# Input projection by pairs of column tiles with seven half-size fp32 products

### What does this kernel compute?

```python
h = rmsnorm(x, lp["norm1_g"]) * (1 + sc1) + sh1
proj = h @ lp["w_in"]
y_r, new_shift, new_wkv = rwkv7_group(proj[..., :RWKV_PROJ], shift0, wkv0, lp)
y_g, new_gla = gla_group(proj[..., RWKV_PROJ:], gla0, lp)
...
# rwkv7_group
ps = p + (xx - p) * lp["mu_shift"]
r, k, v, dw, da, dg = jnp.split(
    ps, [W, 2 * W, 3 * W, 3 * W + DECAY_LORA, 3 * W + DECAY_LORA + AAA_LORA], axis=-1)
...
# gla_group
q, k, v, dgt, og = jnp.split(p, [KW, 2 * KW, 2 * KW + GW, 2 * KW + GW + GLA_GATE_RANK], axis=-1)
log_alpha = jax.nn.log_sigmoid(
    (dgt @ lp["w_gla_gate_up"] + lp["b_gla_gate"]).astype(jnp.float32)) / GLA_TAU
```

### What does the change do?

Two column tiles (A11 A12 and A21 A22 by halves of the contraction) are taken together with the two halves of the tokens. Seven products of half the contraction and half the tokens replace eight, by the form of Strassen and Winograd. Sums of weights are made by GpSimd for each pair, differences of the input once by VectorE. Three groups of two banks hold the products; in each a second product accumulates on the first, and ScalarE or VectorE reads the group between the two. VectorE adds the parts up in the rows. Several buffers become one, the four v tiles of GLA move from behind the four rounds into them, and the order of VectorE's and GpSimd's work changes with that. The filler goes from 17 to 34 products.

```diff
+        W2 = sb("w_pair", [P, 2, 2, KT, P])
+        w_dg = sb("w_dg", [P, KT, 32])
+        S1, S2, S4 = [sb(n, [P, HALF_K, P]) for n in ("S1", "S2", "S4")]
+        T1, T2, T4 = [sb(n, [P, HALF_K, TH]) for n in ("T1", "T2", "T4")]
+        B11, B21, B22 = hT[:, 0:HALF_K, 0:TH], hT[:, HALF_K:KT, 0:TH], hT[:, HALF_K:KT, TH:T]
+        B12 = T3 = hT[:, 0:HALF_K, TH:T]
...
+        PAIRS = []
+        for j in range(NJ):
+            PAIRS += [(j * P, RW + j * P), (v0 + j * P, 2 * RW + j * P)]
+        for p in range(2):
+            PAIRS += [(q0 + p * P, k0 + p * P), (g0 + (2 * p + 1) * P, g0 + 2 * p * P)]
+        QK, GG = [2 * NJ, 2 * NJ + 2], [2 * NJ + 1, 2 * NJ + 3]
...
+            A11, A12, A21, A22 = [[W2[:, u, t, HALF_K * h:HALF_K * h + HALF_K, :] for u in range(2)] for t, h in ((0, 0), (0, 1), (1, 0), (1, 1))]
+            def sums(i):
+                u = i % 2
+                pool.wait_ge(sg(f"pair{i % 2}_loaded"), 32 * (i // 2 + 1))
+                need(pool, sg("P5_done"), i)
+                G_.tensor_tensor(S1[:, :, :], A21[u], A22[u], ALU.add).then_inc(sg("S1_made"), 1)
+                need(pool, sg("P6_done"), i)
+                pool.wait_ge(sg("S1_made"), i + 1)
+                G_.tensor_tensor(S2[:, :, :], S1[:, :, :], A11[u], ALU.subtract).then_inc(sg("S2_made"), 1)
+                G_.tensor_tensor(A21[u], A11[u], A21[u], ALU.subtract).then_inc(sg("S3_made"), 1)
+            def last_sum(i):
+                need(pool, sg("P3_done"), i)
+                pool.wait_ge(sg("S2_made"), i + 1)
+                G_.tensor_tensor(S4[:, :, :], A12[i % 2], S2[:, :, :], ALU.subtract).then_inc(sg("S4_made"), 1)
...
-            def project(dst, w):
-                for i, (lo, hi) in enumerate(CHUNKS):
-                    for q in range(KT):
-                        mm = pe.matmul(out_of(dst, i), w[:, q, :], hT[:, q, lo:hi], start=q == 0, stop=q == KT - 1)
-                return mm
...
+            def product(g, w, tokens, begins):
+                for h in range(2):
+                    for q in range(HALF_K):
+                        mm = pe.matmul(banks[:, 512 * (2 * g + h):512 * (2 * g + h) + CH], w[:, q, :], tokens[:, q, CH * h:CH * h + CH],
+                                       start=begins and q == 0, stop=q == HALF_K - 1, skip_group_check=not begins)
+                return mm
+            def pair(i, before_P1=(), before_P6=()):
+                w = W2[:, i % 2]
+                first, second = slice(0, HALF_K), slice(HALF_K, KT)
+                pe.wait_ge(sg(f"pair{i % 2}_loaded"), 32 * (i // 2 + 1))
+                need(pe, sg("C11_kept"), i)
+                for name, value in before_P1:
+                    pe.wait_ge(sg(name), value)
+                product(P1_BANKS, w[:, 0, first, :], B11, True).then_inc(sg("P1_done"), 1)
+                pe.wait_ge(sg("S2_made"), i + 1)
+                if i == 0:
+                    pe.wait_ge(sg("T_made"), 2)
+                need(pe, sg("C21_made"), i)
+                for name, value in before_P6:
+                    pe.wait_ge(sg(name), value)
+                product(P6_BANKS, S2, T2, True).then_inc(sg("P6_done"), 1)
+                pe.wait_ge(sg("S1_kept"), i + 1)
+                product(P1_BANKS, w[:, 0, second, :], B21, False).then_inc(sg("P2_done"), 1)
+                pe.wait_ge(sg("S3_made"), i + 1)
+                if i == 0:
+                    pe.wait_ge(sg("T_made"), 4)
+                pe.wait_ge(sg("U2_made"), i + 1)
+                product(P6_BANKS, w[:, 1, first, :], T3, False).then_inc(sg("P7_done"), 1)
+                need(pe, sg("C12_made"), i)
+                product(P5_BANKS, S1, T1, True).then_inc(sg("P5_done"), 1)
+                pe.wait_ge(sg("U3_made"), i + 1)
+                product(P6_BANKS, w[:, 1, second, :], T4, False).then_inc(sg("P4_done"), 1)
+                pe.wait_ge(sg("S4_made"), i + 1)
+                pe.wait_ge(sg("C22_made"), i + 1)
+                product(P5_BANKS, S4, B22, False).then_inc(sg("P3_done"), 1)
...
+                at = slice(CH * (n % 2), CH * (n % 2) + CH)
+                for s in range(4):
                     for r in range(4):
-                        mm = pe.matmul(banks[32 * r:32 * r + 32, 512 * (A + i):512 * (A + i) + hi - lo], W["k"][:, 2 * r + s, 0:32],
-                                       hT[:, 2 * r + s, lo:hi], start=s == 0, stop=s == 1)
-            mm.then_inc(sg("k_done"), 1)
-            mod_turn(NJ - 1, 2)
-            pe.wait_ge(sg("bonus_used"), NJ)
+                        q = 2 * r + s % 2
+                        to = banks[32 * r:32 * r + 32, 512 * n:512 * n + CH]
+                        twice = n >= 2 and q < HALF_K
+                        if s >= 2 and not twice:
+                            continue
+                        tokens = (B11 if n < 2 or s < 2 else T1)[:, q, at] if q < HALF_K else (B21 if n < 2 else B22)[:, q - HALF_K, at]
+                        mm = pe.matmul(to, w_dg[:, q, :], tokens, start=s == 0, stop=s == (3 if twice else 1))
+            mm.then_inc(sg("dg_done"), 1)
...
+            pair(GG[0], (("dg_made", 1),), (("z_read", 2),))
+            pe.wait_ge(sg("C21_made"), GG[0] + 1)
+            pe.wait_ge(sg("C12_made"), GG[0] + 1)
             gate_rank(1)
-            gla("q1", A, ("made_A", NJ + 2))
-            gla("k1", B, ("z_read", 4))
-            gla("ga1", A, ("made_R", NJ + 2))
-            gla("gb1", B, ("made_K", NJ + 2))
-            gla("vb1", A, ("made_W", NJ + 2))
+            pair(QK[1], (), (("z_read", 4),))
+            pair(GG[1])
             pe.wait_ge(sg("ada_added"), PIECES)
-            keep_running(pe, mod_bank, c["ident"], 17)
+            keep_running(pe, mod_bank, c["ident"], 34)
...
+            def keep_first(i, *waits):
+                act.wait_ge(sg("P1_done"), i + 1)
+                for name, value in waits:
+                    need(act, sg(name), value)
+                nc.scalar.copy(first_half(tile_rows(i)[1]), two_banks(P1_BANKS)).then_inc(sg("S1_kept"), 1)
...
+            def sigmoid(name, dst, src, count):
+                nc.scalar.activation(dst, src, ACT.Exp, scale=-1.0).then_inc(sg(name + "_exp"), 1)
+                act.wait_ge(sg(name + "_exp"), count)
+                nc.scalar.activation(dst, dst, ACT.Ln, bias=1.0).then_inc(sg(name + "_log"), 1)
+                act.wait_ge(sg(name + "_log"), count)
+                nc.scalar.activation(dst, dst, ACT.Exp, scale=-1.0).then_inc(sg(name + "_sig"), 1)
...
+            V.tensor_tensor(T1[:, :, :], B12, B11, ALU.subtract).then_inc(sg("T_made"), 1)
+            dve.wait_ge(sg("T_made"), 1)
+            V.tensor_tensor(T2[:, :, :], B22, T1[:, :, :], ALU.subtract).then_inc(sg("T_made"), 1)
+            dve.wait_ge(sg("T_made"), 2)
+            V.tensor_tensor(T4[:, :, :], B21, T2[:, :, :], ALU.subtract).then_inc(sg("T_made"), 1)
...
+            V.tensor_tensor(T3, B22, B12, ALU.subtract).then_inc(sg("T_made"), 1)
...
+            def take_U2(i, *waits):
+                dve.wait_ge(sg("S1_kept"), i + 1)
+                dve.wait_ge(sg("P6_done"), i + 1)
+                for name, value in waits:
+                    need(dve, sg(name), value)
+                rows = tile_rows(i)
+                V.tensor_tensor(second_half(rows[0]), first_half(rows[1]), two_banks(P6_BANKS), ALU.add).then_inc(sg("U2_made"), 1)
+            def take_U3(i):
+                dve.wait_ge(sg("P7_done"), i + 1)
+                rows = tile_rows(i)
+                V.tensor_tensor(second_half(rows[1]), first_half(rows[1]), two_banks(P6_BANKS), ALU.add).then_inc(sg("U3_made"), 1)
+            def take_C22(i):
+                dve.wait_ge(sg("P5_done"), i + 1)
+                dve.wait_ge(sg("U3_made"), i + 1)
+                to = second_half(tile_rows(i)[1])
+                V.tensor_tensor(to, to, two_banks(P5_BANKS), ALU.add).then_inc(sg("C22_made"), 1)
+            def take_C21(i):
+                dve.wait_ge(sg("P4_done"), i + 1)
+                to = first_half(tile_rows(i)[1])
+                V.tensor_tensor(to, to, two_banks(P6_BANKS), ALU.add).then_inc(sg("C21_made"), 1)
+            def take_C12(i):
+                dve.wait_ge(sg("P3_done"), i + 1)
+                dve.wait_ge(sg("U2_made"), i + 1)
+                to = second_half(tile_rows(i)[0])
+                V.tensor_tensor(to, to, two_banks(P5_BANKS), ALU.add).then_inc(sg("C12_made"), 1)
...
+                i = 2 * j
+                if j:
+                    gated(j - 1)
+                take_U2(i)
+                if j:
+                    scaled(j - 1)
+                take_U3(i)
+                take_C22(i)
+                take_C21(i)
+                complete(i, 1)
+                if j == 0:
+                    dve.wait_ge(sg("lora_made"), 3)
                 need(dve, sg("k_squared"), j)
-                token_mix("k", mix["k"], col("mu", j + 4), "k_mixed", bass.ds(4 + j, 1), 3 * j + 1)
-                dve.wait_ge(sg("k_mixed"), 2 * j + 2)
```

(220 more changed lines are left out.)

335 lines of the change are left out of this document (148 added, 187 removed).

### What did one profiled run look like?

One profiled execution on the slowest core, in us unless ns is written; L12 is line 12 of the kernel. 1 busy time (PEld: TensorE's weight loads), 2 busy tenths in 40 slices (PEclk: granted clock), 3 DMA queues, 4 the chain that ended last, 5 costly groups with the idle time before them and its releaser, 6 DMA issues. The chain is left out here.

```text
span 1448.9 us, 24081 instructions
## 1 busy us (share of the span) xinstructions
PE 1361.8 (94%) x9861; PEld 968.1 (67%) x9861; DVE 473.5 (33%) x914; ACT 362.5 (25%) x733; POOL 225.3 (16%) x509
## 2 busy tenths in 40 slices
PE   5999999999999888999999999589999999999984
PEld 4566666656666767667766776278887787877841
DVE  4245556450021224445544454350000010000028
ACT  6331422320111232334333442101111111111113
POOL 4101111113000213331233110010000000000043
PEclk9999999999999999999999999789999999999998
DMA  9425365353223584234323411199689988898663
GB/s 357 123 89 199 121 219 196 96 191 99 74 76 79 134 255 115 79 85 124 104 79 85 128 49 45 37 376 396 248 307 376 398 327 322 296 361 319 229 256 137
DMA packets 194440, 274.76 MB, mean 190 GB/s; under 512 B 44224, under 2 KB 114942, under 8 KB 194328
## 3 DMA queue, kind: packets, MB, share of 16 engines
q1 hardware_dynamic: 170168, 223.13, 46.0%
q0 software_dynamic: 12176, 39.29, 7.0%
q10 hardware_dynamic: 11984, 10.76, 2.2%
HBM read 215.60 MB, written 57.54 MB: 189 GB/s over the span
## 5 line engine op out<-in xcount | busy, mean ns | idle before, releaser
L2695 PEld LDWEIGHTS banks<-moe_xT,moe_shared 128*128 128x128 f32 x2048 | 259.5, 191 | 10.5 <-issue 7.8
L2695 PE MATMUL banks<-moe_xT,moe_shared 128*128 128x128 f32 (+4 forms) x2048 | 262.4, 290 | 2.2 <-DMA moe_shared<-w_expert_up 1.4
L1522 PE MATMUL banks<-mixer_w_out,mixer_yT 128*128 128x512 f32 x256 | 119.7, 612 | 3.2 <-DVE mixer_yT L2134 3.2
L747 PE MATMUL banks<-xT,w_v 128*128 128x352 f32 (+1 forms) x384 | 118.7, 469 | 1.9 <-ACT sig_w L910 1.9
L747 PE MATMUL banks<-xT,w_k 128*128 128x352 f32 (+1 forms) x384 | 118.4, 468 | 0.0
L747 PE MATMUL banks<-xT,w_r 128*128 128x352 f32 (+1 forms) x384 | 118.3, 468 | 0.0
L2726 PE MATMUL banks<-moe_shared,moe_hid 128*128 128x512 f32 x256 | 112.5, 592 | 0.0
L747 PEld LDWEIGHTS banks<-xT,w_v 128*128 128x128 f32 x384 | 72.5, 190 | 45.7 <-issue 2.9
L747 PEld LDWEIGHTS banks<-xT,w_r 128*128 128x128 f32 x384 | 73.0, 190 | 44.1
L747 PEld LDWEIGHTS banks<-xT,w_k 128*128 128x128 f32 x384 | 72.9, 190 | 43.9
L3057 DVE TENSOR_TENSOR moe_hid<-moe_sil,banks 128x256 f32<-128x256 f32 (+4 forms) x16 | 7.4, 461 | 243.7 <-PE banks L2695 243.7
(11 more groups left out here) (508 smaller groups left out, 1935.7 us busy)
## 6 DMA issues: line engine op xcount, KB each, us to landing
moe_shared<-w_expert_gate SPq DMA_DIRECT2D x16, 2048.0 KB, 9.9
moe_shared<-w_expert_up SPq DMA_DIRECT2D x16, 2048.0 KB, 14.0
moe_shared<-w_expert_down SPq DMA_DIRECT2D x16, 2048.0 KB, 11.7
feats<-w_ada SPq DMA_DIRECT2D x8, 2048.0 KB, 8.3
wada<-w_ada SPq DMA_DIRECT2D x4, 2048.0 KB, 23.2
expert_rows<-moe_xTo SPq DMA_DIRECT2D x16, 512.0 KB, 14.5
expert_rows<-moe_yrow ACTq DMA_DIRECT2D x15, 512.0 KB, 6.8
moe_shared<-w_ada_final SPq DMA_DIRECT2D x3, 2048.0 KB, 14.2
```

The lines of the kernel that those rows point to most:

```text
L747: mm = pe.matmul(out_of(dst, i), w[:, q, :], hT[:, q, lo:hi], start=q == 0, stop=q == KT - 1)
L1522: mm = pe.matmul(psum[4 - 2 * half][:, :], yT[:, q, :], w_out[:, q, 512 * half:512 * half + 512], start=begins and q == 4 * part, stop=end ...
L2695: mm = pe.matmul(bank[:, i * n:(i + 1) * n], wt[:, p % 2, q, (t0 + i) * P:(t0 + i + 1) * P], xT[:, p % 2, q, 0:n], start=q == 0, stop=q == ...
```

### How fast was the old version?

| | us |
|---|---|
| median of 3 runs (1441.09 to 1444.13) | 1443.43 |
| the profiled execution: span | 1448.9 |
| TensorE matmul busy | 1361.8 (94%) |
| VectorE busy | 473.5 (33%) |
| ScalarE busy | 362.5 (25%) |
| GpSimd busy | 225.3 (16%) |
| projection stage, first to last projection matmul | 62.8 to 479.1 |

### What happened to the run time?

Faster: a run takes 2.7% less time than it did.

The changed kernel takes 1407.32 us (median of 4 runs, 1403.24 to 1410.85) against 1443.78 us for the kernel before in the same comparison: 36.5 us less, ratio 0.973, 95% interval 0.970 to 0.976 (the quotient of the two medians is 0.975). The spans of the two profiled executions, 1448.9 and 1401.4 us, differ by 47.5 us: the first lies 5 us above the median of its kernel, and the second is the fastest of the four runs of the other (1403.24 us).

The account below looks back on a forecast made before the run. TensorE was taken to set the pace where the change acts. Sum: 1443.4 - 41 (columns) + 2 (late additions) + 1 (second gate product) + 1.5 (gate-rank projection) + 2.5 (stage end) = 1409 us, between 1401 and 1420.

Parts of the forecast that it names:

- Columns give back 41 us: Projection products on TensorE: a pair takes 26.2 us, 3.4 us less, so 12 pairs give back 41 us, all on the path.
- 2 us allowed for additions of VectorE that come late: Hand-overs in the pairs: most VectorE additions from PSUM hide behind a 3.7 us product; late ones add 2 us.
- 1 us where the second gate product follows a pair directly: Second gate product, directly behind a pair: 1 us allowed as added time.
- 1.5 us for the gate-rank projection, which computes some sums twice: Gate-rank projection: computing some sums twice adds 1.5 us.
- 2.5 us at the end of the stage: Stage end: addition, sigmoid, product before the store, and doubled filler of about 7.9 us against 5.5 us, add 2.5 us.
- The other side: Two hand-overs per pair: VectorE late by 2 us or more, 12 x 4 us, about 1452 us; slower by over 0.2%: 0.03.

### Why was the prediction right, and where its terms were off?

The main cause is the number of matmul columns. The projection stage was bound by TensorE, and the change takes an eighth of the columns out of it and hides nearly all that it adds. 24 column tiles at 14.62 us (start to start, 350.9 us) became 12 pairs of seven products at 3.67 us (308.0 us), 42.9 us less, and 36.5 us were measured on the whole kernel: 1407.3 us against 1443.8, where 1409 us had been forecast. With an eighth product put back in each pair the kernel took 1455.6 us, against 1445.9 for the kernel before beside it, and the stage's products became 44.0 us longer, 12 times 3.67. With an eighth of the columns left out of the kernel before, in its old order, its stage ended 43.7 us earlier, 4.1 us ahead of the changed kernel's. So the gain is the columns, and the rest of the change costs 4.1 us, 3.5 of them at the stage's end.

Step by step:

- Columns give back 41 us: they gave 42.9. The forecast read the pace from busy time divided by the count of records, 0.3085 and 0.117 us, and laid a line between them, which made 0.234 us for 272 columns. Busy time contains the tail of each run's last record, which the next one overlaps, so it is not quite the pace. The distance from start to start has no tail: 14.62 / 48 = 0.3046 us before and 3.667 / 16 = 0.2292 us after. The first products of the stage, before:

```profile
62.82 14.79 PE L747 MATMUL banks<-xT,w_k 128*128 128x352 f32 x48
77.44 14.79 PE L747 MATMUL banks<-xT,w_r 128*128 128x352 f32 x48
```

and after:

```profile
61.52 3.83 PE L825 MATMUL banks<-xT,w_pair 128*128 128x272 f32 x16
65.19 3.83 PE L825 MATMUL banks<-T,S 128*128 128x272 f32 x16
```

  The pace after, 229.2 ns, is 272 columns at 1.2 a ns, 226.7 ns, plus 2.5 ns, at a granted clock of 1.00; the pace before comes out of the same sum with its 362.7 columns on average (304.7 ns). The Trainium skill, "TensorE: Matmul & The Clock Gate", section "Back-to-back issue gap", gives the distance between isolated matmuls at the full clock as N / 2.4 + 2.5 ns. If an fp32 record passes its 272 columns twice, an estimate from that is 229.2 ns, and this trace agrees.
- 2 us allowed for additions of VectorE that come late: none came late. TensorE waited for no hand-over in a pair. In eleven of the twelve pairs the first addition was done 2.6 us or more before the product that needs it; in the tenth it was 0.7 us before, so there it was close. With VectorE held up by three more additions, some 2.3 us, at two places of each pair, only 2.4 us of 55 showed; with seven, all 24 delays showed, 61.7 us.
- 1 us where the second gate product follows a pair directly: 0.9 us.
- 1.5 us for the gate-rank projection, which computes some sums twice: 5.6 us in place of 3.9, so 1.7. What was missed is that the 2.1 us for which TensorE had stood idle behind it, in the kernel before, ahead of the modulation's next piece, are gone.
- 2.5 us at the end of the stage: here the reasoning missed a link. From the last product to the next stage it was 5.4 us before and is 9.2 us after, 3.8 more. The forecast took the length of the filler for the whole time, while the next stage began 1.5 us after the filler was over. The last chain (addition, sigmoid, product, store) ended its store's issue at 440.7 us, 4.3 us after the last product, and such a store landed 2.7 us after its issue. With the filler back at 17 products the stage still needed 8.1 us, so 2.7 of the 3.8 us belong to that chain and 1.1 us to the filler.
- The other side, in which VectorE comes late twice in a pair and the kernel takes 1452 us: the mechanism is real, since the run with seven more additions took 1497.8 us, but the program keeps 2.6 us of room to it at all but one of the 24 hand-overs, and 0.7 us at that one. It would also have been worse than priced there: waits of 61.7 us made the stage 89.9 us longer.

The errors are small and partly cancel. The terms measured in the stage sum to -42.9 + 0.9 + 1.7 - 2.1 + 3.8 = -38.6 us, against -39.6 us for the start of the next stage, in which the first product also came 1.3 us earlier than before. That is scatter and not the change: among the five experiments it came at 61.4 us (the old order), and at 61.4, 62.9, 63.0 and 63.6 us (the new one). The sum forecast was -34 us. The measured -36.5 us lies between, with an interval of 34 to 44 us. The forecast also left the next stage as it was, and that held by luck: there a wait of 4.9 us for a transfer went away, while TensorE ran the same work 6.7 us longer at a lower granted clock (last section).

That ScalarE and VectorE read a bank pair in the middle of its sum and that the next product then adds to it cost nothing that the trace shows. The Trainium skill, "PSUM — Partial Sum Buffer", section "The four PSUM rules", says that hardware "allows a synchronised read of a partial sum in the middle of an accumulation group"; each pair here does so at all three groups of banks, and the products around the reads keep their 3.67 us.

### What carries over to other kernels?

Here TensorE had next to no idle time in the stage, and a scheme that trades an eighth of the fp32 columns for additions on other engines was worth nearly that eighth, since every addition had a whole product between its writer and its reader. Before you try it elsewhere, look for the tightest hand-over of all of them in the trace and not for a typical one: here most had 2.6 us of room and one 0.7 us. Take the pace of a stream of matmuls from start to start, not from busy time over count. At the end of a stage count the chain behind the last product link by link up to the landing of its store, as nothing hides it.

### What did the runs show of the hardware?

- Short waits can cost TensorE more than their own length. In the stage with 24 waits of 2.3 to 4.8 us (seven more additions on VectorE) 61.7 us of waiting lengthened the products' stretch by 89.9 us: TensorE was busy 400.2 us in place of 371.9 for the same products, and the granted clock of the stage was 0.95 in place of 1.00. Behind one wait of 2.45 us a product took 5.42 us instead of 3.67, at a granted clock of 0.68, which is a part at the 1.2 GHz level and a part at 2.4. Not every wait has this: behind the next one, of 2.31 us, the clock stayed at 1.00, and 13 of the 24 products behind a wait were slow. With three more additions in place of seven the only two such waits, 1.4 and 1.0 us, had none behind them. The Trainium skill ("TensorE: Matmul & The Clock Gate", section "A second HAM failure mode: psum-queue depth-cycling") describes a kernel in which short idle times between groups of matmuls make the clock fall and rise again and cost throughput, and this trace agrees.
- The recurrence stage, whose code is the same, shows a wait and the clock trade places. Up to the first output projection it took 99.6 us before and 99.7 after. TensorE's stretch of it before, after, and in the run with seven more additions in the projection (length, busy time, granted clock, DMA share, GB/s):

```profile
485.20:584.80 99.60, 89.17 (x1129) 0.95 0.63 173
445.60:545.30 99.70, 95.84 (x1129) 0.86 0.63 173
537.70:632.40 94.70, 85.65 (x1128) 0.98 0.67 182
```

  Before, TensorE stood 4.9 us in this stage for one transfer:

```profile
PE banks L1469 <- DMA feats<-feature_major: 4.9, 1, 4.9
```

  After, that wait is gone, but the same work keeps TensorE busy 6.7 us longer, with the granted clock down to 0.73 between 460 and 480 us. In the third run, with the clock at 0.98 and 1.6 us of that wait, the stage is 5 us shorter. So a lower clock probably costs time here, and some 5 us may lie in this stage; no run changed the clock alone, so that is not shown, nor is what brought it down.
